# Startup loads moved to ScalarE's queue, and one wait taken out ahead of the expert loads

**Profiler page.** One profiled execution on the slowest core, in us unless ns is written; L12 is line 12 of the kernel. 1 busy time (PEld: TensorE's weight loads), 2 busy tenths in 40 slices (PEclk: granted clock), 3 DMA queues, 4 the chain that ended last, 5 costly groups with the idle time before them and its releaser, 6 DMA issues. The chain is left out here.

```text
span 1003.3 us, 16024 instructions
## 1 busy us (share of the span) xinstructions
PE 870.8 (87%) x6734; PEld 429.2 (43%) x6734; DVE 327.6 (33%) x714; ACT 181.3 (18%) x337; POOL 61.8 (6%) x142
## 2 busy tenths in 40 slices
PE   3778869999999997289999999986899999999850
PEld 3324423333333332158888788855333333333210
DVE  6665751121111211263430138248211211121117
ACT  2302500000000000041121670455100000000003
POOL 1000010011100000000000000000100000001000
PEclk9779779999999999689999999988899999999985
DMA  8999899999999999889022001224799999999986
GB/s 314 396 423 421 351 421 419 419 420 358 369 421 393 411 422 422 326 311 334 1 84 84 1 6 79 85 91 184 302 420 420 352 329 405 420 390 417 421 310 243
DMA packets 58697, 310.90 MB, mean 310 GB/s; under 512 B 8157, under 2 KB 11533, under 8 KB 27897
## 3 DMA queue, kind: packets, MB, share of 16 engines
q1 hardware_dynamic: 48496, 279.57, 69.5%
q0 software_dynamic: 6336, 17.83, 4.8%
q10 hardware_dynamic: 3793, 12.46, 3.5%
HBM read 294.16 MB, written 21.28 MB: 314 GB/s over the span
## 5 line engine op out<-in xcount | busy, mean ns | idle before, releaser
L757 PE MATMUL banks<-ring,work 128*32 128x512 f32 x1872 | 271.2, 598 | 7.1 <-DMA ring<-in_moe_w_up_dram 5.4
L757 PE MATMUL banks<-work 128*32 128x512 f32 x624 | 141.5, 593 | 0.0
L757 PEld LDWEIGHTS banks<-ring,work 128*32 128x32 f32 x1872 | 72.4, 110 | 135.1 <-issue 129.6
L779 PE MATMUL banks<-ring,work 128*32 128x512 f32 x1008 | 129.1, 596 | 0.0
L970 PE MATMUL banks<-hT,ring 128*128 128x272 f32 x512 | 118.6, 393 | 1.1 <-issue 0.8
L970 PEld LDWEIGHTS banks<-hT,ring 128*128 128x128 f32 x512 | 96.9, 190 | 22.8 <-issue 2.0
L1748 DVE SCALAR_TENSOR_TENSOR work<-banks,work 128x512 f32<-128x512 f32 x44 | 33.0, 751 | 189.1 <-PE banks L779 188.3
L757 PE MATMUL banks<-hT,work 128*32 128x512 f32 x320 | 71.9, 594 | 0.0
L779 PEld LDWEIGHTS banks<-ring,work 128*32 128x32 f32 x1008 | 36.5, 110 | 71.8 <-issue 71.8
L1735 DVE TENSOR_TENSOR work<-work,banks 128x512 f32<-128x512 f32 x22 | 15.1, 688 | 147.2 <-PE banks L757 147.2
L779 PE MATMUL banks<-work 128*32 128x512 f32 x240 | 58.6, 600 | 3.7 <-DMA work<-in_moe_w_down_dram 2.5
(11 more groups left out here) (286 smaller groups left out, 871.9 us busy)
## 6 DMA issues: line engine op xcount, KB each, us to landing
ring<-in_w_mod_dram SPq DMA_DIRECT2D x48, 1024.0 KB, 19.5
ring<-in_moe_w_up_dram SPq DMA_DIRECT2D x48, 1024.0 KB, 11.8
ring<-in_moe_w_gate_dram SPq DMA_DIRECT2D x42, 1024.0 KB, 10.6
ring<-in_moe_w_down_dram SPq DMA_DIRECT2D x42, 1024.0 KB, 14.3
work<-in_moe_w_gate_dram SPq DMA_DIRECT2D x14, 1024.0 KB, 11.1
work<-in_moe_w_down_dram SPq DMA_DIRECT2D x14, 1024.0 KB, 12.9
work<-in_moe_w_up_dram SPq DMA_DIRECT2D x12, 1024.0 KB, 12.7
hT<-in_moe_w_gate_dram SPq DMA_DIRECT2D x8, 1024.0 KB, 11.6
```

The costliest lines, as they stand in the source:

```text
L757: last = pe.matmul(bank[part][c0:c0 + cn, :], xe[b][:, k, c0:c0 + cn], w[:, kk, :], start=(k == 0), stop=(k == DC - 1))
L779: last = pe.matmul(bank[2 + half][c0:c0 + cn, :], hidT[b][:, k, c0:c0 + cn], w[:, kk, half * HALF:(half + 1) * HALF], start=(k == 0), stop ...
```

**Starting point.**

| | us |
|---|---|
| time, median of 3 runs | 1005.01 (1004.61 to 1006.23) |
| time of the profiled execution | 1005.01 |
| its span | 1003.3 |
| TensorE busy | 870.8 (87%) |
| VectorE busy | 327.6 (33%) |
| ScalarE busy | 181.3 (18%) |

**Computes.**

```python
for i in range(DEPTH):
    mod = cs @ w_mod[i] + b_mod[i]                     # cs = silu(c), w_mod[i]: 1024 x 6144
    sh1, sc1, g1, sh2, sc2, g2 = jnp.split(mod, 6, axis=-1)
    h = modulate(x, norm_g[i, 0], sh1, sc1)
    mix = pool_mixer(h, ...) if i % 2 == 0 else recurrent_block(h, ...)
    x = x + g1[:, None, :] * mix
    h2 = modulate(x, norm_g[i, 1], sh2, sc2)
    x = x + g2[:, None, :] * moe(h2, router_w, router_b, w_gate[i], w_up[i], w_down[i])
y = rmsnorm(x, final_g)

# moe: the router picks a group of experts, then two experts in it
hid = jax.nn.silu(hg) * hu * gates                     # hg, hu: token x expert x 512
out = jnp.einsum('tef,efd->td', hid, w_down)
```

**Patch.** Two things. SyncE no longer waits for `gathered0` ahead of the first routed expert's load, in either layer. And `pw`, `rw` and `rb` go from SyncE's queue, where they stood between pieces 7 and 8 of `w_mod`, to the end of ScalarE's startup loads, while ScalarE's loads of `x_sample` and the states are now issued behind its first Exp, the Silu of the conditioning and a copy.

```diff
@@ load_moe (SyncE)
                     if not expert:
                         sp.wait_ge(rt[l]["order_ready"], l + 1)
-                        sp.wait_ge(ts["gathered0"], 16 * (l * OF_PARITY[0] + 1))
                     x = SLOT[u]
@@ start of SyncE's program
             sp.dma_start(xtok, x_prompt[0].rearrange("(j p) d -> p j d", p=P)).then_inc(in_loaded, 16)
-            load_mod(range(SPB))
-            sp.dma_start(pw, pool_w[0].rearrange("g (k p) n -> p g k n", p=P)).then_inc(static_loaded, 16)
-            sp.dma_start(rw[:, :, :], router_w.rearrange("(k p) e -> p k e", p=P)).then_inc(static_loaded, 16)
-            sp.dma_start(rb[:, :], router_b.partition_broadcast(P)).then_inc(static_loaded, 16)
-            load_mod(range(SPB, NSL))
+            load_mod(range(NSL))
@@ start of ScalarE's program
             load_small(act, SMALL[0::2])
+            act.wait_ge(lam_exp, 1)
+            act.activation(small2[:, DC:2 * DC], small2[:, 0:DC], ACT.Exp).then_inc(lam_exp, 1)
+
+            act.wait_ge(turned_out, 4)
+            act.activation(scT[:, :, 0:NQ].rearrange("p c n -> p n c"), craw.rearrange("p (n c) -> p n c", n=NQ),
+                           ACT.Silu).then_inc(silu_c, 1)
+
+            act.wait_ge(silu_c, 1)
+            act.copy(silu_kept[:, :, :], scT[:, :, 0:NQ]).then_inc(silu_c, 1)
             act.dma_start(xtok_s[0:NS, :], x_sample.rearrange("b s d -> (b s) d")).then_inc(in_loaded, 16)
             act.dma_start(st_rows[0:NB * PB, 0, :], state_pool_buf[0].rearrange("b r d -> (b r) d")).then_inc(state_loaded, 16)
             act.dma_start(st_rows[0:NB * CH, 1, :], state_conv_buf[0].rearrange("b r d -> (b r) d")).then_inc(state_loaded, 16)
             act.dma_start(st_rows[0:NB, 2, :], state_lru_h[0]).then_inc(state_loaded, 16)
-            act.wait_ge(lam_exp, 1)
-            act.activation(small2[:, DC:2 * DC], small2[:, 0:DC], ACT.Exp).then_inc(lam_exp, 1)
-
-            act.wait_ge(turned_out, 4)
-            act.activation(scT[:, :, 0:NQ].rearrange("p c n -> p n c"), craw.rearrange("p (n c) -> p n c", n=NQ),
-                           ACT.Silu).then_inc(silu_c, 1)
-
-            act.wait_ge(silu_c, 1)
-            act.copy(silu_kept[:, :, :], scT[:, :, 0:NQ]).then_inc(silu_c, 1)
+            act.dma_start(pw, pool_w[0].rearrange("g (k p) n -> p g k n", p=P)).then_inc(static_loaded, 16)
+            act.dma_start(rw[:, :, :], router_w.rearrange("(k p) e -> p k e", p=P)).then_inc(static_loaded, 16)
+            act.dma_start(rb[:, :], router_b.partition_broadcast(P)).then_inc(static_loaded, 16)
```

More of the change, by code:

```diff
@@ L1081, in _ @@
             load_small(act, SMALL[0::2])
[L1082 to L1085, removed]
             act.wait_ge(lam_exp, 1)
@@ L1094, in _ @@
             act.copy(silu_kept[:, :, :], scT[:, :, 0:NQ]).then_inc(silu_c, 1)
+            act.dma_start(xtok_s[0:NS, :], x_sample.rearrange("b s d -> (b s) d")).then_inc(in_loaded, 16)
+            act.dma_start(st_rows[0:NB * PB, 0, :], state_pool_buf[0].rearrange("b r d -> (b r) d")).then_inc(state_loaded, 16)
+            act.dma_start(st_rows[0:NB * CH, 1, :], state_conv_buf[0].rearrange("b r d -> (b r) d")).then_inc(state_loaded, 16)
+            act.dma_start(st_rows[0:NB, 2, :], state_lru_h[0]).then_inc(state_loaded, 16)
+            act.dma_start(pw, pool_w[0].rearrange("g (k p) n -> p g k n", p=P)).then_inc(static_loaded, 16)
+            act.dma_start(rw[:, :, :], router_w.rearrange("(k p) e -> p k e", p=P)).then_inc(static_loaded, 16)
+            act.dma_start(rb[:, :], router_b.partition_broadcast(P)).then_inc(static_loaded, 16)
             def mod_rows(n):
```

**Predicted.** Layer 1's experts were taken as bound by the chain from first gather to gate matmuls, the start by full DMA engines. 1005.0 + 4.5 (gather) - 0.5 (startup) = 1009.0 us, range 1003.5 to 1013.5.

**Outcome.** New time over old: 1.0155, so slower.

The kernel after takes 1021.03 us (median of 4 runs, 1019.81 to 1021.59) against 1005.55 us before: 1.0155 times the time, 95% interval 1.0138 to 1.0174, which is 15.5 us more. The profiled execution has a span of 1020.3 us against 1003.3.

A forecast was written before the change was run, and what follows sets the result against it.

The forecast's parts named there:

- The gather lands up to 5.9 us later, counted as 4.5: Start of layer 1's experts: first gather on full DMA engines, median 10.2 us against 4.3; up to 5.9 us more, counted 4.5.
- The early expert loads give nothing back, and the removed wait is worth nothing in layer 0: Layer 1: first tile's pieces already there, later loads wait for slots; layer 0: engines full either way. No gain in either.
- The startup gains 0 to 3 us, counted as 0.5: Kernel start: engines full from 15 to 60 us, same bytes due before first pool matmul; gain 0 to 3 us, counted 0.5.
- ScalarE may stand on the long issue, but a later wait for pieces partly hides that: Kernel start: ScalarE may start its squares late, partly hidden by the later wait for pieces; no size given.

**Why the forecast had the right side and the wrong size.**

The main cause: ScalarE stood 22.15 us on the issue of the router's bias load before it could start the squares of the first norm, and that made some 11 of the 15.5 us. Some 5 more come from the first gather of layer 1, which now runs on full DMA engines. With only the startup loads moved the kernel took 1017.29 us against 1004.82; with only the wait taken out, 1010.59. The forecast was 1009.0 us with a range of 1003.5 to 1013.5; 1021.03 was measured, against 1005.55 before.

- *The gather lands up to 5.9 us later, counted as 4.5.* Right. It took 8.90 us instead of 4.26, 4.64 us more. Without the wait SyncE issues six loads of 1 MB as soon as the experts' order is written (702.79 to 705.79 us), the gather is issued at 714.96 us, and from 710 to 720 us the engines were at 1.01 and 421 GB/s. With the wait alone taken out the gather took 9.19 us, and the kernel 5.8 us more. The Trainium skill, DMA: Bandwidth & Descriptors, section "Queues, rings and completion order", says that each engine takes turns between the queues that have work, a whole packet at a time; by that rule a gather waits behind a packet of the expert loads at each turn. The 4.26 and 8.90 us agree with it in direction; no run here shows the turns themselves.
- *The early expert loads give nothing back, and the removed wait is worth nothing in layer 0.* Right. In layer 1 the first gate matmul was 15.5 us late and the end 17.1 us, so none of it was recovered. In layer 0, with the wait alone taken out, the gate matmuls started at 149.01 us against 148.95.
- *The startup gains 0 to 3 us, counted as 0.5.* Wrong, and this is the step that failed. The startup cost about 11 us: the experts' order of layer 0 was written at 134.82 us instead of 123.40. The forecast asked how many bytes are due by when, and there it was nearly right: TensorE's waits for pieces of `w_mod` did not get worse (none against 3.5 us), and with the startup moved but the bias load issued behind the squares the kernel took 1.5 us more than before, where 0.5 us less had been counted. What it left out of the sum is what the issue itself does to the engine that makes it.
- *ScalarE may stand on the long issue, but a later wait for pieces partly hides that.* The forecast named the mechanism and put no term for it into its sum; this is where the 11 us are missing. It had the row for one: the router's load held SyncE for 19.20 us before the change. ScalarE stood 5.67 us on that load and 22.15 us on the bias behind it, so its squares began at 39.23 us instead of 21.89, 17.3 us late. That something hides part of it was right too: the second group of `w_mod` matmuls began 17.8 us late and ended 11.4 us late, at 73.1 us instead of 61.8. The 3.5 us of waits for pieces had gone, as forecast; the rest came from the group's matmuls themselves, which took 7.07 us instead of about 10, and that was not forecast. This cover is 6.5 us deep, and the squares were 17.3 us late.
- That it is the stand, and not the moved bytes, one experiment shows: with the startup loads moved and the wait kept, putting the bias load's issue behind ScalarE's squares brought the kernel from 1017.29 to 1006.35 us. That the stand is so long because of the company, another shows: with SyncE's pieces held back until the small loads had landed, the issues of the router's weights and bias took 5.74 us together instead of 27.8, and the kernel took 1005.19 us in one run.

What stays open: why exactly an issue stands. The traces fit a queue that takes only so much unfinished work: the pool and the router weights are 1,024 rows each, and the bias's issue ended at 39.2 us, while the pool weights ahead of it were still landing (44.2 us). No run here varied the number of rows, so this is not shown. And the two parts measured alone add to 12.5 + 5.8 = 18.3 us against 15.5 for both; that difference lies within the intervals.

**What to carry to other kernels.**

A DMA issue is an instruction of the engine that makes it: before a load with many small rows goes to another engine's queue, look up how long its issue took where it is now, and ask what that engine has to compute next. In these runs the time of an issue changed with the work unfinished around it, in its own queue and in the others: the same bias load took 22.15 us to issue, 5.14 or 0.35. So put such loads behind the engine's first critical work, or keep them on an engine that only issues: there the router's load held SyncE for 19.20 us, and TensorE's waits for pieces came to 3.5 us. And a wait that leaves the DMA engines idle just ahead of a small transfer on the critical path may be paying for itself. Here taking it out alone cost 5.8 us and gave nothing back: from 730 to 800 us TensorE was busy for all 70 us with the wait and without it.

**What the runs showed of the hardware that was not expected.**

- The issue of the bias load, 128 rows of 64 bytes, held ScalarE for 22.15 us when 1 MB of pool weights and the router's weights stood ahead of it in its queue and SyncE issued 12 pieces of 1 MB beside it; 5.14 us when SyncE had issued none; and 0.35 us at 43 us of the kernel, with the pool weights about to land (44.3 us) and the router's not landed until 62.8.
- The pool weights landed 33.3 us after their issue beside SyncE's pieces, and 9.0 us after it without them.
- Row stores suffer as the gather does: with the wait gone SyncE waited 16.5 us for stores of `x_rows` in layer 1. The 512 KB stores took a median of 10.2 us to land, where before the change they took 2.6; the last, of 128 KB, took 13.9 (issued at 708.36 us) instead of 1.9.

```profile
SPq L481 <- DVE order L1640: 28.8, 1, 28.8
SPq L492 <- DMA x_rows<-work: 16.5, 1, 16.5
```

- TensorE's granted clock (1.00 is the upper level, 2.4 GHz, and 0.50 the lower, 1.2 GHz) changed with the startup: from 60 to 80 us it was 0.76 in the kernel before, 0.85 in the kernel after, and 1.00 both with the pieces held and with the bias load's issue later. With the pieces held this made up for late matmuls: four matmuls of the same shape took 1.88 us at 67 us of the kernel, and 3.48 us at 63 us in the kernel before.
